# Key/value weights stored piece by piece, a five-place ring for the raw pieces, and 20 warm-up products instead of 12

## The diff under test

The host stores the key/value weights as eight separate blocks of 128 rows, where a piece was a strided slice of one matrix before. Raw pieces and items now go through one ring of five places; the first four hold raw pieces (three did before), and the first item takes the fifth. The load of piece 4 moves ahead of that of the own frames, and the masks move behind the second load of `xt`. The own frames' sum of squares is taken by TensorE behind piece 6 (it was behind piece 3), and the norm of the own frames on VectorE is one run of eight operations behind all eight low parts, where three had been ahead of piece 6 and five ahead of piece 7. The second `tok` is moved back on ScalarE and VectorE. The warm-up has 20 products where it had 12. One small buffer (`p_sn`) moves to where `u_c` lies. The diff without that last part:

```diff
@@ -71,12 +71,12 @@
 W_FIRST = CHUNKS[0][1]
 
 HALVES = [(slice(0, HD), slice(HD, P)), (slice(HD, P), slice(0, HD))]
-WARM = 12
+WARM = 20
 QUAD = 32
 MASKS = P + NS + P
 K_NEW_IN = 6
-RAW = 3
-SLOTS = RAW + 2
+SLOTS = 5
+RAW = SLOTS - 1
 
 
 def build(nc, x_tiles, x_rows, x_own, w_kvf, w_blocks, w_outs, small, squares, masks,
@@ -184,18 +184,18 @@
         kn = put("kn", [P, 2, AD], F32)
         keys_end = spot[0]
 
-        w_raw = put("w_raw", [P, RAW, KVF], F32)
         ring_at = spot[0]
-        ring = put("ring", [P, SLOTS - RAW, KD * P], F32)
+        ring = put("ring", [P, SLOTS, KVF], F32)
+        side_at = spot[0]
         spot[0] += 2 * KD * P * 4
 
-        early, _ = region(ring_at + KD * P * 4, spot[0])
+        early, _ = region(ring_at + RAW * KVF * 4, spot[0])
         xr1 = early("xr1", [P, KD * P], F32)
         xo = early("xo", [P, KD, OC], F32)
-        sample_p, _ = region(ring_at + 2 * KD * P * 4, spot[0])
+        sample_p, _ = region(side_at, spot[0])
         p_s = sample_p("p_s", [P, PAST], F32)
         pt_s = sample_p("pt_s", [P, PB, P], F32)
-        o_s = region(ring_at + 2 * KD * P * 4)[0]("o_s", [P, P], F32)
+        o_s = region(side_at)[0]("o_s", [P, P], F32)
         first = spot[0]
 
         put, spot = region(first)
@@ -427,16 +426,16 @@
             def load_w(k):
                 if k >= RAW:
                     sp.wait_ge(w_low_made, k - RAW + 1)
-                sp.dma_start(w_raw[:, k % RAW, :], w_kvf[:, k, :]).then_inc(raw_loaded[k % RAW], 16)
+                sp.dma_start(ring[:, k % RAW, :], w_kvf[k]).then_inc(raw_loaded[k % RAW], 16)
 
             def load_item(n):
                 i = slot(n)
                 if n >= SLOTS:
                     sp.wait_ge(*item_spent(n - SLOTS))
-                elif i < RAW:
-                    sp.wait_ge(w_low_made, KD)
-                elif i == RAW + 1:
+                elif i == RAW:
                     sp.wait_ge(x_low_made, 2)
+                else:
+                    sp.wait_ge(w_low_made, KD - RAW + i + 1)
                 sp.dma_start(item(*ITEMS[n]), w_blocks[n]).then_inc(block_loaded[i], 16)
 
             sp.dma_start(small_f[:, :], small).then_inc(small_loaded, 16)
@@ -448,21 +447,22 @@
             load_w(2)
             load_x_part(1, XK, KD, x_loaded[1])
             load_w(3)
+            load_w(4)
             sp.dma_start(xo[:, :, :], x_own).then_inc(xo_loaded, 16)
-            load_w(4)
+            load_w(5)
             sp.dma_start(squares_f[:, :], squares).then_inc(consts_loaded, 16)
-            sp.dma_start(masks_f[:, :], masks).then_inc(consts_loaded, 16)
-            load_w(5)
             load_xt(0)
             load_w(6)
             load_w(7)
             load_item(0)
             load_x(2)
+            load_item(1)
             load_xt(1)
-            load_item(1)
+            sp.dma_start(masks_f[:, :], masks).then_inc(consts_loaded, 16)
+            load_item(2)
             load_xt(2)
             sp.dma_start(lf[:, NEW + 1:NB, :], cached_lf).then_inc(cache_lf_loaded, 16)
-            for n in range(2, 5):
+            for n in range(3, 5):
                 load_item(n)
             load_x(3)
             load_item(5)
@@ -613,21 +613,21 @@
             w_high(2)
             x_high(1)
             w_high(3)
+            w_high(4)
             act.wait_ge(xo_loaded, 16)
             act.activation(own_sq, xo[:, :, :], ACT.Square).then_inc(own_squared, 1)
-            w_high(4)
             w_high(5)
+            w_high(6)
+            w_high(7)
+            tok(0)
             act.wait_ge(own_summed, 1)
             act.activation(r_own[:, :], ps[:, 6, 0:OC], ACT.Sqrt, scale=1.0 / DM, bias=eps_c[:, :]).then_inc(own_rooted, 1)
-            tok(0)
-            for k in range(6, KD):
-                w_high(k)
-            tok(1)
             square_a(0)
             square_b(0)
+            k_root(0)
             x_high(2)
-            k_root(0)
             take_vf(0)
+            tok(1)
             square_a(1)
             square_b(1)
             k_root(1)
@@ -954,24 +954,21 @@
 
             link(dve.tensor_scalar(gq_new[:, :], gq[:, :], HD ** -0.5, None, ALU.mult))
             dve.tensor_tensor(gq_prompt[:, :], gq_new[:, :], gk[:, :], ALU.mult)
-            for k in range(4, 6):
+            for k in range(4, KD):
                 w_lower(k)
+            tok(0)
             dve.wait_ge(own_rooted, 1)
             link(dve.reciprocal(r_own[:, :], r_own[:, :]))
-            own_norm(0, 3)
-            w_lower(6)
-            own_norm(3, KD)
-            w_lower(7)
-            tok(0)
-            tok(1)
+            own_norm(0, KD)
+            k_sum(0)
+            k_norm(0)
+            x_low(2)
             dve.wait_ge(consts_loaded, 32)
             dve.tensor_copy(ident_b[:, :], ident)
             dve.tensor_copy(future_b[:, :], masks_f[:, 0:P])
             dve.tensor_copy(mask_s_b[:, :], masks_f[:, P:P + NS])
             dve.tensor_copy(sel_s[:, :], masks_f[:, P + NS:MASKS]).then_inc(consts_made, 1)
-            k_sum(0)
-            x_low(2)
-            k_norm(0)
+            tok(1)
             k_sum(1)
             k_norm(1)
             take_block(0)
@@ -1281,7 +1278,7 @@
                         m = chunk(p, c, k)
                         if k == KD - 1:
                             m.then_inc(chunk_made, 1)
-                if k == 3:
+                if k == 6:
 
                     pe.wait_ge(own_folded, 3)
                     pe.matmul(ps[:, 6, 0:OC], ones_f[:, :], own_sq[:, 0, :], start=True, stop=True).then_inc(own_summed, 1)
@@ -1583,7 +1580,7 @@
     q, z32 = np.arange(P), np.float32(0)
     hidden = np.float32(-1e30)
     shared = {
-        "w_kvf": by_row_block(np.concatenate([w[:, AD:3 * AD], w[:, f0:f0 + NH]], axis=1)),
+        "w_kvf": np.concatenate([w[:, AD:3 * AD], w[:, f0:f0 + NH]], axis=1).reshape(KD, P, KVF),
         "w_blocks": np.stack([pieces[kind][m].reshape(P, KD * P) for kind, m in ITEMS]),
         "w_outs": np.stack(out_blocks).reshape(NOUT, P, KD * P),
         "cached_lf": a["cache_logf"][0, 0].reshape(PB, P, NH).transpose(1, 0, 2),
```

More of the change, by code:

```diff
@@ L209, in build @@
         run = put("run", [P, 2, CJ + PB, NH], F32)
+        p_sn = region(spot[0])[0]("p_sn", [P, NS], F32)
         u_c = put("u_c", [P, PB, NH], F32)
@@ L212, in build @@
         neg_c2 = put("neg_c2", [P, PB, NH, 2], F32)
-        p_sn = put("p_sn", [P, NS], F32)
         pt_sn = put("pt_sn", [P, P], F32)
@@ L367, in item @@
         def item(kind, m):
-            i = slot(ITEMS.index((kind, m)))
-            return w_raw[:, i, 0:KD * P] if i < RAW else ring[:, i - RAW, :]
+            return ring[:, slot(ITEMS.index((kind, m))), 0:KD * P]
         def item_ready(kind, m):
@@ L542, in w_high @@
                 act.wait_ge(raw_loaded[k % RAW], 16 * (k // RAW + 1))
-                act.activation(w_hi[:, k, c0:c1], w_raw[:, k % RAW, c0:c1], ACT.Copy, scale=gx[:, k:k + 1]).then_inc(
+                act.activation(w_hi[:, k, c0:c1], ring[:, k % RAW, c0:c1], ACT.Copy, scale=gx[:, k:k + 1]).then_inc(
                     w_high_made if c1 == KVF else w_first_high, 1)
@@ L850, in w_lower @@
                 dve.wait_ge(high, n)
-                dve.scalar_tensor_tensor(out=w_lo[:, k, c0:c1], in0=w_raw[:, k % RAW, c0:c1], scalar=gx[:, k:k + 1],
+                dve.scalar_tensor_tensor(out=w_lo[:, k, c0:c1], in0=ring[:, k % RAW, c0:c1], scalar=gx[:, k:k + 1],
                                          in1=w_hi[:, k, c0:c1].bitcast(F32), op0=ALU.mult, op1=ALU.subtract).then_inc(low, 1)
```

## The program it belongs to

```python
h = rmsnorm(x, norm_g)
q, k, v, g_a, f_pre, cb, cc, ch, g_c = jnp.split(h @ w_in, SPLIT_POINTS, axis=-1)
q, k = rmsnorm(q, q_g), rmsnorm(k, k_g)            # per head, 8 heads of 64
logf = log_sigmoid(f_pre + b_f); c = cumsum(logf)
att = softmax(q @ k.T / 8 + c_q - c_k, causal) @ v # cached keys and values ahead of the new ones
z = cb * conv3(cc * ch)
out = x + concat[rmsnorm(att) * silu(g_a), rmsnorm(z) * silu(g_c)] @ w_out
```

## The kernel as it stood

| | before |
|---|---|
| time, median of 3 runs (lowest, highest) | 216.09 us (216.08, 216.24) |
| the profiled execution's own time | 215.98 us |
| its span on the slowest core (all cores) | 213.8 us (210.7 to 213.8) |
| busy: TensorE products, TensorE weight loads | 202.8 us (95%), 192.9 us (90%) |
| busy: VectorE, ScalarE, GpSimd | 114.2, 99.8, 17.3 us |
| the chain that ended last, by engine | TensorE 77%, DMA 16%, rest 7% |
| read from memory, written | 35.14 MB, 1.37 MB |

### One profiled run, no edit

How to read it: one execution, slowest core, us unless ns; L and a number is a source line. 1 busy time by engine, 2 the same in 40 slices (tenths; PEclk the granted TensorE clock), 3 DMA queues, 4 the chain that set the end, 5 groups by cost and what they waited for, 6 DMA issues and landing times.

```text
span 213.8 us, 3883 instructions; the slowest of 8 cores (210.7 to 213.8 us)
## 1 busy us (share of the span) xinstructions
PE 202.8 (95%) x1553; PEld 192.9 (90%) x1553; DVE 114.2 (53%) x272; ACT 99.8 (47%) x182; POOL 17.3 (8%) x36
## 2 busy tenths in 40 slices
PE   8099999999999999999999999999999999999994
PEld 8099899989999999999979999899998788888993
DVE  0175493816546623696651264316568687677442
ACT  2375554644763544521334554718284347644410
POOL 6000500000000000000010000110130000000233
PEclk9769999999999999999999999999999999999999
DMA  5989993899554543145239932195268950000003
GB/s 86 272 267 293 288 308 146 205 299 357 231 199 147 190 152 152 20 179 196 98 95 302 349 143 100 12 374 205 98 217 245 354 187 0 3 0 0 3 0 109
DMA packets 12674, 36.77 MB, mean 172 GB/s; under 512 B 1776, under 2 KB 3952, under 8 KB 12656
## 3 DMA queue, kind: packets, MB, share of 16 engines
q1 hardware_dynamic: 12656, 36.52, 52.8%
HBM read 35.14 MB, written 1.37 MB: 171 GB/s over the span
## 4 chain that ended last, share of the span: by engine, by line
PE 77%; DMA 16%; SPq 2%; ACT 2%; DVE 1%; issue 1%; POOLq 0%
PE ps L1246 20%; PE ps L1205 10%; PE ps L1207 10%; PE ps L1206 10%; DMA xt<-in_x_rows 8%; PE ps L1487 7%; DMA w_raw<-in_w_kvf 5%; PE ps L1472 4%; DMA w_raw<-in_w_blocks 3%; PE ps L1461 3%; PE ps L1445 2%; PE ps L1446 2%; PE ps L1447 2%; PE ps L1236 2%; ACT xt L550 1%; PE ps L1353 1%
## 5 line engine op out<-in xcount | busy, mean ns | idle before, releaser
L1205 PE MATMUL ps<-w_hi,xh 128*128 128x320 f32 (+1 forms) x192 | 64.2, 334 | 5.1 <-DVE xh L846 5.0
L1207 PE MATMUL ps<-w_hi,xh 128*128 128x320 f32 (+1 forms) x192 | 62.0, 323 | 0.0
L1206 PE MATMUL ps<-w_lo,xh 128*128 128x320 f32 (+1 forms) x192 | 62.0, 323 | 0.0
L1205 PEld LDWEIGHTS ps<-w_hi,xh 128*128 128x128 f32 x192 | 36.7, 191 | 5.9 <-issue 5.4
L1206 PEld LDWEIGHTS ps<-w_lo,xh 128*128 128x128 f32 x192 | 36.7, 191 | 0.0
L1207 PEld LDWEIGHTS ps<-w_hi,xh 128*128 128x128 f32 x192 | 36.7, 191 | 0.0
L1246 PE MATMUL ps<-ho,w_raw 128*128 128x140 f32 (+1 forms) x224 | 29.1, 283 | 0.4 <-DMA w_raw<-in_w_blocks 0.4
L1246 PEld LDWEIGHTS ps<-ho,w_raw 128*128 128x128 f32 x224 | 28.1, 189 | 0.7 <-issue 0.6
L1246 PE MATMUL ps<-ho,ring 128*128 128x140 f32 (+1 forms) x160 | 20.8, 283 | 0.0
L1246 PEld LDWEIGHTS ps<-ho,ring 128*128 128x128 f32 x160 | 20.1, 189 | 0.0
L851 DVE SCALAR_TENSOR_TENSOR w_lo<-w_raw,small_f,w_hi 128x1032 fp32r<-128x1032 f32 (+2 forms) x9 | 10.6, 1174 | 14.4 <-ACT w_hi L543 14.4
(11 more groups left out here) (210 smaller groups left out, 276.8 us busy)
## 6 DMA issues: line engine op xcount, KB each, us to landing
w_raw<-in_w_blocks SPq DMA_DIRECT2D x18, 512.0 KB, 7.6
ring<-in_w_blocks SPq DMA_DIRECT2D x14, 512.0 KB, 6.0
w_raw<-in_w_kvf SPq DMA_DIRECT2D x8, 516.0 KB, 7.1
xt<-in_x_rows SPq DMA_DIRECT2D x8, 512.0 KB, 6.4
outs<-in_w_outs SPq DMA_DIRECT2D x8, 512.0 KB, 11.5
xr<-in_x_tiles SPq DMA_DIRECT2D x6, 512.0 KB, 6.3
xr<-in_x_tiles SPq DMA_DIRECT2D x2, 384.0 KB, 9.7
xo<-in_x_own SPq DMA_DIRECT2D x1, 568.0 KB, 7.5
```

The lines of the kernel that those rows point to most:

```text
L1205: pe.matmul(out, a_hi, b_hi_, start=first, stop=False)
L1206: pe.matmul(out, a_hi, b_lo_, start=False, stop=False)
L1207: return pe.matmul(out, a_lo, b_hi_, start=False, stop=last)
```

## Timing with the edit

Run time went up by 0.6%.

The changed kernel takes 217.21 us (median of five runs, 216.70 to 218.56) where the kernel before takes 216.09: a ratio of 1.006, with a 95% interval of 1.0038 to 1.0081. By the ratio it is 1.3 us slower (by the medians 1.1), and the forecast was 214.5 us.

A forecast was written before the change was run, and what follows sets the result against it. TensorE was taken to set the time, busy for 202.8 of 213.8 us, with its idle time at the start. Gains of 0.8 + 0.4 + 0.4 = 1.6 us gave 214.5 us, range 213.0 to 216.3.

The forecast's parts named there:

- That all of a gain in the opening would be kept, as TensorE is hardly ever idle behind it: Whole kernel after the opening stage: the summed gain of 1.6 us was to be kept in full.
- That the clock would stay up through the shorter idle time: TensorE's start: 2 us of idleness leaves the clock up, so piece 0's 18 products take 2.8 us instead of 5.0.
- That 0.8 us of the 2.2 us from the clock would be left: Opening stage to tile 2: low part of tile 2 ends near 39.3 us, where tile 2 began at 40.15, leaving 0.8.
- The 18 products of piece 0, put at 2.8 us: TensorE's first products on x: 2.8 us instead of 5.0 with the clock up, a gain of 2.2 us.
- That `ho` would be ready near 35.3 us, after a wait of 1.1 us: End of the opening stage: own sum behind piece 6, then root, reciprocal and eight own-norm operations; TensorE waits 1.1 us.
- That the wait of 0.40 us for an item would vanish: TensorE's wait for an item at 44.33 us: gone, as items are loaded earlier, a gain of 0.4 us.
- That pieces that lie together land sooner, put at 0.4 us: Weight piece loads: pieces that lie together may land somewhat sooner, a gain of 0.4 us.
- The strongest way to the other side: Start: clock falls in the remaining 2 us idleness; 0.9 us lost against 0.4 won, 216.6 us; chance of slower 0.11.

## Review

### Why the prediction was wrong

The main cause of the measured 1.3 us: the change moved ScalarE's second sum of squares of `xt` behind the values of tile 0. These wait for tile 0's key sum on VectorE, which in turn now waits for the own norm, as that was moved back as a whole. The load of the next `xt` waits for this sum, at the head of the only load queue. The third `xt` load was issued at 37.8 to 39.5 us on the eight cores (32.1 to 35.9 before), and on the slowest core the fourth `xt` was used at 56.8 us (51.9 before on the same core). The forget logits came late, and TensorE waited 0.6 to 1.8 us for them on seven of eight cores, where it had never waited; on the slowest core the clock fell after that and took some 1.7 us more. With that one call moved into a gap of ScalarE and all the rest of the change kept, the wait is gone on all cores and the kernel takes 0.9995 times the time before (0.9974 to 1.0016), where the change took 1.006 (1.0038 to 1.0081). The place matters, and not only that it is earlier: with the first two sums of `xt` both put back where they had stood, the wait for `lf` was gone too, but TensorE waited up to 0.8 us for tile 2, as ScalarE stood waiting for the second `xt`; with the own norm put back as well that wait was 1.4 to 2.5 us and the ratio 1.0085 (1.0049 to 1.012).

The forecast was a ratio of 0.993 (214.5 to 216.09). So of the miss of 0.013, some 2.9 us, this call explains 0.0065 or 1.4 us by the mid values, and the other half is a gain that was not there: even with the call moved, the kernel is no faster than before.

- **That all of a gain in the opening would be kept, as TensorE is hardly ever idle behind it** is the step that failed. It was true of the kernel before, and taken over to one whose loads and small operations stand in another order. The diff shows the second sum of `xt` and the load of `xt` that waits for it; the prediction followed only VectorE's chain to `ho` and tile 2, and not the queue. In its place stood a wait of 0.6 to 1.8 us for `lf` on seven of eight cores.
- **That the clock would stay up through the shorter idle time** was right for six of eight cores; on the other two it stood at 0.50 to 0.77 at 10.5 to 14.5 us. The length of the idle time doesn't separate them: 1.6 us on core 2 was followed by 0.54, and 1.8 us on core 5 by 1.00. The Trainium skill, "TensorE: Matmul & The Clock Gate", section "What's actually happening", says that the default state is the throttled one, that activity releases it, and that the moment of the switch depends on a window that runs freely; that one program kept the clock on six cores and lost it on two agrees.
- **That 0.8 us of the 2.2 us from the clock would be left** at tile 2 was wrong in what it was counted from. It was reckoned on the slowest core, where x came at 10.6 us, with the low parts as they came there. Four other cores had begun at 8.1 to 8.6 us and reached own block 0 at 34.0 to 34.7 us; after the change all reach it at 34.3 to 36.0 us. Tile 2 began at 38.1 to 39.8 us, in the mean at 39.1, where it had begun at 37.7 to 40.2, in the mean at 38.9: the core reckoned on won 1.4 us there, and the mean of the cores lost 0.2. The 18 products of piece 0, put at 2.8 us, took 3.6 to 5.2 (4.9 to 5.8 before), as TensorE at the full clock waits for low parts, up to 1.8 us in all on a core, and on two cores the clock fell. With the longer warm-up alone the kernel took 1.0014 times the time before (0.9997 to 1.003).
- **That `ho` would be ready near 35.3 us, after a wait of 1.1 us**, was right: 1.0 to 1.1 us on all cores, at 34.3 to 36.0 us and 35.3 in the mean. It came so although x was ready at 8.1 to 9.3 us and not at 10.6, as piece 2 could not start before its low part, at 15.7 to 17.1 us. With the own sum put back early the changed kernel came down to 0.9976 (0.9947 to 1.0006). Put late in the kernel before, it cost only 0.0017 (-0.0003 to 0.0037), so that much of what it costs here seems to go by way of the late `xt`.
- **That the wait of 0.40 us for an item would vanish** was right: no core waits for one ahead of tile 3. But only two of the eight cores had waited for one before (0.4 and 0.7 us), so it was no gain of the whole chip.
- **That pieces that lie together land sooner, put at 0.4 us**, had no row behind it, and no run shows it. The median time from the issue of a piece to its landing was 6.4 to 7.7 us on the eight cores before and 8.0 to 9.5 after, with four places to load ahead into instead of three.
- **The strongest way to the other side** was named as the clock falling with the new wait for `ho` (216.6 us). The time did end on that side, but the cost came from a wait that the prediction didn't name.

Not settled: what the layout piece by piece and the ring of five places do by themselves, since neither was run alone. The changed kernel itself was not timed on the two chips of the experiments, so it is compared with them by way of the kernel before. From the last product to the end of the span the cores took 3.0 to 3.2 us before and 3.0 to 4.6 us after; in the kernels of the experiments it was 3.0 to 4.2 us, and what makes it longer wasn't tried.

### What to carry to other kernels

Where one queue issues all loads in program order, an operation that frees a buffer is as urgent as all loads behind the one that waits for it. Before such an operation is moved back, look up when that load is issued, what stands behind it in the queue, and who uses it last. Read a gain at the start on all cores and not on the slowest alone: a faster engine there only meets the pace of the loads. And look for gaps of the busy-looking engine: ScalarE's wait of 3 us for the key sum was long enough for the whole operation.

### What the runs showed of the hardware

A wait of TensorE of some 2 us in the middle of dense work can cost the clock. After 1.82 us (`lf`, core 3 after) and after 1.98, 2.02 and 2.49 us (tile 2, cores 7, 6 and 3 with both parts put back) the granted clock stood at 0.50 to 0.70 in the next two stages of 2 us, and on core 3 that made a wait of 1.8 us cost about 3.5 us. But the length of the wait alone does not decide it: after 2.07 us on cores 0 and 5 of that same kernel, 1.74 us (`lf`, core 1 with the own sum early) and 1.34 us (`lf`, core 5 after) the clock stayed at 1.00.
